# Own rows' projection and MLP as unsplit fp32 matmuls in bands of 32 rows, from 20 tile places, in a streaming encoder layer

### Which function is being tuned?

```python
x = x + jnp.concatenate([att, ml], axis=-1) @ p['w_out']        # (rows, 2048) @ (2048, 2048)
hn = rms_norm(x, p['norm2_w'])
x = x + jnp.square(jax.nn.relu(hn @ p['w_up'])) @ p['w_down']   # 2048 -> 8192 -> 2048
```

### Which lines change?

The own rows' matmuls read the raw fp32 tiles. The 96 rows are three groups of 32; block g (512 output columns) of row group r goes to the 32-partition band (3g + r) mod 4 of PSUM, so that 12 matmuls of 32 stationary columns make a tile and go round the four bands. Splits, their buffers and their semaphores go; x_out and y are laid out by bands on the host. The MLP goes by 4 groups of 2048 hidden columns. Raw tiles have 20 places in a plain ring, nine of them over x_parts, and a place is free when TensorE has read it. Loads of the first five B tiles (before: four) stand between stage A's last quarters. The last head's K_ tile runs first, then MK, MV and V_ together, quarter of k by quarter of k; its evacuations and convolution follow stage A.

```diff
+LAST_WIDE = (K_, MK, MV, V_)
+LAST_ORDER = [(K_, q) for q in range(4)] + [(n, q) for q in range(4) for n in (MK, MV, V_)]
...
+GROUPS = D_FF // D_MODEL
+MLP = [(kind, f, k) for kind, f in ((UP, 0), (UP, 1), (DOWN, 0), (UP, 2), (DOWN, 1), (UP, 3), (DOWN, 2), (DOWN, 3)) for k in range(KT)]
...
+def band_of(g, r):
+    return (ROW_GROUPS * g + r) % BANDS
...
-RING_A, RING_M, RING_X = 4, 1, 6
+RING_A, RING_M, RING_X = 4, 2, 9
+PLACES_B = [Z_SLOT, M_SLOT, M_SLOT + 1, 2, 3, *(X_SLOT + i for i in range(4)), 1, X_SLOT + 4, X_SLOT + 5, 0,
+            *(X_SLOT + i for i in range(6, RING_X)), W_SLOT, W_SLOT + 1, G_SLOT, R_SLOT]
+RING_B = len(PLACES_B)
...
-BETWEEN_QUARTERS = {LATE + 2: 0, LATE + 5: 1, LATE + 8: 2, LATE + 10: 3}
+BETWEEN_QUARTERS = {LATE - 12: 0, LATE - 8: 1, LATE - 4: 2, LATE + 8: 3, LATE + 10: 4}
...
             def load(b):
+                if b < RING_B:
+                    first_free(slot_of(b))
+                else:
+                    tenant_used(b - RING_B)
...
-                    sp.wait_ge(b_lo_ready, 2 * (split_of(tenant_before(b)) + 1))
...
-            def three_passes(out, hi, lo, half, cols, start, stop):
-                for n_, (x, part) in enumerate(((hi, 0), (hi, 1), (lo, 0))):
-                    last = nc.tensor.matmul(out, x, b_half(part, half)[:, cols], start=start and n_ == 0, stop=stop and n_ == 2)
-                return last
...
+            def rows_block(b, g, stationary, bank, first, end):
+                for r in range(ROW_GROUPS):
+                    last = nc.tensor.matmul(psum[band(band_of(g, r)), bank + g, :], stationary(r), raw(b)[:, g * BLOCK:(g + 1) * BLOCK],
+                                            start=first, stop=end, skip_group_check=True)
+                return last
+
+            def rows_tile(b, stationary, bank, first, end, by_block=None):
+                for g in range(4):
+                    if b == B_TILES - 1:
+                        pe.wait_ge(x_loaded[g], 32)
+                    elif g == 0:
+                        pe.wait_ge(raw_loaded[slot_of(b)], load_count(b))
+                    last = rows_block(b, g, stationary, bank, first, end)
+                    if by_block is not None:
+                        last.then_inc(by_block, 1)
+                if by_block is None:
+                    last.then_inc(b_used, 1)
...
             up(0)
-            for f in range(1, BLOCKS):
+            for f in range(1, GROUPS):
                 up(f)
                 down(f - 1)
-            down(BLOCKS - 1)
+            down(GROUPS - 1)
...
-            def split_rows(i, sides=(0, 1)):
-                b = place_of(i)
-                act.wait_ge(raw_loaded[SLOT_OF[b]], load_count(b))
-                for half in (2 * i + side for side in sides):
...
-                    nc.scalar.activation(b_half(0, half), raw(b)[:, half % 2 * HALF:(half % 2 + 1) * HALF],
-                                         ACT.Copy).then_inc(b_hi_ready, 1)
...
             last_head = HEADS - 1
-            split_mix(1, slice(HEADS, 2 * HEADS - 1))
-            split_rows(0)
-            silu(last_head)
             qk(last_head)
-            decay_sums(last_head)
+            evacuate(last_head, MK)
+            evacuate(last_head, MV)
+            evacuate(last_head, V_)
             scores_taken(0)
+            for g in (2, 0, 1, 3):
+                unused = band(band_of(g, ROW_GROUPS))
+                dve.wait_ge(wide_taken, wide_of(last_head, {0: MK, 1: MV, 2: K_, 3: V_}[g]) + 1)
+                nc.vector.memset(psum[unused, g, :], 0.0).then_inc(bands_clear, 1)
+            conv(last_head)
```

More of the change, by code:

```diff
@@ L70, with wide_order, beside @@
 STREAM, ORDER, AT = [None], [], {}
-LAST_TWO = ((0, 0), (0, 1), (1, 0), (0, 2), (1, 1), (0, 3), (1, 2), (1, 3))
+LAST_WIDE = (K_, MK, MV, V_)
+LAST_ORDER = [(K_, q) for q in range(4)] + [(n, q) for q in range(4) for n in (MK, MV, V_)]
+BESIDE = ([(n, q) for n in (MK, K_) for q in range(4)]
+          + [(MV, 0), (MV, 1), (V_, 0), (MV, 2), (V_, 1), (MV, 3), (V_, 2), (V_, 3)])
+def wide_order(h):
+    return LAST_WIDE if h == HEADS - 1 else WIDE
+def beside(h, n, q):
+    return BESIDE[LAST_ORDER.index((n, q))] if h == HEADS - 1 else (n, q)
 def weave():
     for h in range(HEADS):
-        for n in WIDE:
+        for n in wide_order(h):
             t, own = len(STREAM), []
@@ L91, in weave @@
                 STREAM.append(e)
[L92 to L95, removed]
+            if h == HEADS - 1:
+                if n == LAST_WIDE[-1]:
+                    ORDER.extend((STREAM.index((h, m)), q) for m, q in LAST_ORDER)
                 continue
@@ L127 @@
 BLOCK = 4 * P
-BLOCKS = D_FF // BLOCK
-B_TILES = MLP_AT + 2 * FT
-B_SPLIT = KT + 2 * FT
+GROUPS = D_FF // D_MODEL
+UP, DOWN = "up", "down"
+MLP = [(kind, f, k) for kind, f in ((UP, 0), (UP, 1), (DOWN, 0), (UP, 2), (DOWN, 1), (UP, 3), (DOWN, 2), (DOWN, 3)) for k in range(KT)]
+assert GROUPS == 4 and len(MLP) == 2 * FT
+B_TILES = MLP_AT + len(MLP)
 SAMPLE_KEYS = PAST // 4
@@ L301, in build @@
         lam_p = gcol[:, 0:2, 0:DQK]
-        with nc.sbuf_tensor("raw_m", [P, RING_M, TILE], f32) as raw_m, nc.sbuf_tensor("b_five_hi", [P, HALF], f32r) as b_five_hi:
+        with nc.sbuf_tensor("raw_m", [P, RING_M, TILE], f32) as raw_m:
             pass
@@ L326, in build @@
             pass
[L327 to L334, removed]
+        with (nc.sbuf_tensor("raw_r", [P, TILE], f32) as raw_r, nc.sbuf_tensor("x2", [P, D_MODEL], f32) as x2,
+              nc.sbuf_tensor("xn_T", [P, KT, P], f32) as xn_T, nc.sbuf_tensor("hid", [P, D_MODEL], f32) as hid,
+              nc.sbuf_tensor("relu", [P, 2, BLOCK], f32) as relu, nc.sbuf_tensor("hid_T", [P, 2, KT, P], f32) as hid_T,
+              nc.sbuf_tensor("ssq", [P, 8], f32) as ssq, nc.sbuf_tensor("rstd2", [P, 4], f32) as rstd2):
             pass
@@ L470, in raw, with signals_by_block, used_count, mlp_tile @@
         def raw(b):
-            s = SLOT_OF[b]
+            s = slot_of(b)
             if s < RING_A:
                 return raw_a[:, s, :]
[L474 to L477, removed]
+            if s in (G_SLOT, Z_SLOT, R_SLOT):
+                return {G_SLOT: raw_g[:], Z_SLOT: raw_z[:], R_SLOT: raw_r[:]}[s]
             if s >= W_SLOT:
                 return raw_w[:, s - W_SLOT, :]
-            if s >= N_SLOT:
-                return raw_n[:, s - N_SLOT, :]
-            return raw_x[:, s - X_SLOT, :]
+            if s >= X_SLOT:
+                return raw_x[:, s - X_SLOT, :]
+            return raw_m[:, s - M_SLOT, :]
         def load_count(b):
-            return 16 * SLOT_OF[0:b + 1].count(SLOT_OF[b])
-        def out_bank(g):
-            return psum[0:W, g, :]
+            return 16 * (b // RING_B + 1)
+        def signals_by_block(b):
+            if b < MLP_AT:
+                return MIX[b] == (ROWS, KT - 1)
+            kind, f, k = MLP[b - MLP_AT]
+            return k == KT - 1 and (kind == UP or f == GROUPS - 1)
+        ROW_TILES = [b for b in range(B_TILES) if b >= MLP_AT or MIX[b][0] == ROWS]
+        def used_count(b):
+            return sum(not signals_by_block(a) for a in ROW_TILES if a <= b)
+        def mlp_tile(kind, f, k):
+            return MLP_AT + MLP.index((kind, f, k))
         norm1_loaded = sem("norm1_loaded")
@@ new lines, in tenant_used, with load @@
+            def tenant_used(b):
+                if b < MLP_AT and MIX[b][0] != ROWS:
+                    sp.wait_ge(direct_done, DIRECT.index(MIX[b]) + 1)
+                elif not signals_by_block(b):
+                    sp.wait_ge(b_used, used_count(b))
+                elif b < MLP_AT:
+                    sp.wait_ge(proj_done, 4)
+                else:
+                    sp.wait_ge(up_done, 4 * MLP[b - MLP_AT][1] + 4)
+            def load(b):
+                if b < RING_B:
+                    first_free(slot_of(b))
+                else:
+                    tenant_used(b - RING_B)
@@ L708, in wide_quarter @@
                 s, out = AT[t, q], wide_bank(u)
-                if q == 0 and u > 2:
+                if q == 0 and 2 < u < N_WIDE - 2:
                     pe.wait_ge(wide_taken, u - 1)
@@ L963, in sums_turned @@
                     k = 4 * g + i
-                    last = nc.tensor.transpose(psum[:, 4 + g, i * W:(i + 1) * W], x2[:, k * P:(k + 1) * P], ident[0:W, 0:W])
+                    last = nc.tensor.transpose(psum[:, 4 + g, i * P:(i + 1) * P], x2[:, k * P:(k + 1) * P], ident)
                 last.then_inc(xT_done, 1)
-            def rows_half(i, side, out, hi, lo, first, end):
-                for g in (2 * side, 2 * side + 1):
-                    half = 2 * i + side
-                    if i == B_SPLIT - 1:
-                        pe.wait_ge(last_lo, g + 1)
-                    elif g % 2 == 0:
-                        pe.wait_ge(b_lo_ready, half + 1)
-                    if (i, g) == (KT - 1, 3):
-                        sums_turned(0)
-                    last = three_passes(out(g), hi, lo, half, slice(g % 2 * BLOCK, (g % 2 + 1) * BLOCK), first, end)
```

(192 more changed lines are left out.)

282 lines of the change are left out of this document (79 added, 203 removed).

### What did one profiled run look like?

The page is one execution under the profiler, slowest core; times in us unless marked ns, Lnnn a source line. Parts: engine busy times, 40 slices in busy tenths (PEclk is TensorE's granted clock), DMA queues, the critical chain, the costliest instruction groups (busy, mean ns, idle before and its releaser), DMA issues. The chain is left out here.

```text
span 967.2 us, 12213 instructions; the slowest of 8 cores (960.4 to 967.2 us)
## 1 busy us (share of the span) xinstructions
PE 928.2 (96%) x4571; PEld 707.8 (73%) x4571; DVE 699.1 (72%) x1073; ACT 573.2 (59%) x877; POOL 21.2 (2%) x55
## 2 busy tenths in 40 slices
PE   6999999999999999999998899999999999999998
PEld 5988788777778888888885576677776666666665
DVE  6988855676576554546458599988888778778877
ACT  7766654446445343434345588777777666666665
POOL 1010100000000000000000000000000000000000
PEclk9999999999999999999999999999999999999999
DMA  8887762656555333606179999999999999999994
GB/s 264 263 230 218 171 176 77 139 170 150 153 146 157 90 82 99 172 1 183 45 241 332 345 333 338 336 346 332 343 342 337 326 339 345 335 343 341 339 341 159
DMA packets 58523, 229.22 MB, mean 237 GB/s; under 512 B 6992, under 2 KB 7632, under 8 KB 39040
## 3 DMA queue, kind: packets, MB, share of 16 engines
q1 hardware_dynamic: 56928, 224.55, 72.1%
q0 software_dynamic: 1248, 3.67, 3.2%
q10 hardware_dynamic: 288, 0.22, 0.1%
HBM read 227.05 MB, written 1.37 MB: 236 GB/s over the span
## 5 line engine op out<-in xcount | busy, mean ns | idle before, releaser
L718 PE MATMUL psum<-x_parts,w_hi 128*128 128x512 f32 x896 | 279.9, 393 | 0.2 <-DVE k_T L1604 0.2
L1103 ACT ACTIVATE w_hi<-raw_a 128x512 fp32r<-128x512 f32 (+1 forms) x228 | 140.7, 625 | 204.1 <-PE psum L718 170.7
L1456 DVE TENSOR_TENSOR w_lo<-raw_a,w_hi 128x512 fp32r<-128x512 f32 (+1 forms) x228 | 153.8, 684 | 138.8 <-ACT w_hi L1103 138.4
L718 PEld LDWEIGHTS psum<-x_parts,w_hi 128*128 128x128 f32 x896 | 165.8, 188 | 33.0 <-DVE k_T L1604 0.4
L718 PE MATMUL psum<-x_parts,w_lo 128*128 128x512 f32 x448 | 175.0, 391 | 0.0
L718 PEld LDWEIGHTS psum<-x_parts,w_lo 128*128 128x128 f32 x448 | 84.1, 188 | 18.2
L957 PE MATMUL psum<-b_first,mix_hi 128*96 128x512 f32 x224 | 70.1, 394 | 0.0
L1849 DVE TENSOR_TENSOR b_first<-raw_x,b_first 128x1024 fp32r<-128x1024 f32 x47 | 57.2, 1218 | 0.0
L957 PE MATMUL psum<-b_first,hid_hi 128*96 128x512 f32 x168 | 52.5, 393 | 0.0
L1362 ACT ACTIVATE b_first<-raw_x 128x1024 fp32r<-128x1024 f32 x47 | 49.3, 1049 | 1.6 <-PE psum L957 1.6
L957 PEld LDWEIGHTS psum<-b_first,mix_hi 128*96 128x96 f32 x224 | 35.9, 162 | 15.6 <-DVE b_four L1849 0.4
(11 more groups left out here) (362 smaller groups left out, 1824.0 us busy)
## 6 DMA issues: line engine op xcount, KB each, us to landing
raw_a<-in_proj SPq DMA_DIRECT2D x224, 256.0 KB, 5.0
raw_x<-in_mlp SPq DMA_DIRECT2D x52, 1024.0 KB, 33.2
raw_a<-in_mlp SPq DMA_DIRECT2D x34, 1024.0 KB, 33.5
raw_n<-in_mlp SPq DMA_DIRECT2D x16, 1024.0 KB, 33.2
raw_m<-in_mlp SPq DMA_DIRECT2D x9, 1024.0 KB, 33.2
raw_a<-in_core SPq DMA_DIRECT2D x8, 1024.0 KB, 11.1
raw_x<-in_core SPq DMA_DIRECT2D x8, 1024.0 KB, 10.6
raw_g<-in_mlp SPq DMA_DIRECT2D x8, 1024.0 KB, 33.0
```

Of the source, the lines that this page charges most:

```text
L718: last = nc.tensor.matmul(one_bank(u), stationary, x[:, k, 0:SEQ], start=start, stop=stop)
L1103: nc.scalar.activation(w_hi[:, s % 4, 0:n_], raw_quarter(s)[:, 0:n_], ACT.Copy).then_inc(hi_ready, 1)
L1456: nc.vector.tensor_tensor(w_lo[:, s % 4, 0:n_], raw_quarter(s)[:, 0:n_], w_hi[:, s % 4, 0:n_].bitcast(f32), ALU.subtract).then_inc(lo_read ...
```

### How long did it take before?

| | |
|---|---|
| time, median of 3 runs | 972.97 us (971.36 to 975.1) |
| the profiled execution's own time | 969.02 us |
| its span, slowest core | 967.2 us (cores 960.4 to 967.2) |
| PE busy | 928.2 us (96%), 4571 matmul records |
| PEld busy | 707.8 us (73%) |
| DVE busy | 699.1 us (72%) |
| ACT busy | 573.2 us (59%) |
| bytes moved | 229.22 MB, mean 237 GB/s |
| chain that ended last | DMA 21%, PE 18%, DVE 5%, ACT 1% |

### Did it help?

New time over old: 1.0061, so slower.

The changed kernel took 979.1 us (median of 9 runs, 977.91 to 980.97). Its ratio to the kernel before, run beside it, is 1.0061, 95% interval 1.0046 to 1.0075: 6 us slower, where 20 us less was forecast. (Ratios here leave disturbed executions out; the medians of some experiments hold such executions, so the experiments are compared by their ratios.) The cores' spans are 969.4 to 976.9 us, and the profiled core is the slowest.

The account below looks back on a forecast made before the run. From about 500 us the kernel was taken as bound by its tile stream. An earlier start moves the last byte from near 953 to near 943; 4.5 us of rest make the span 948, and about 5 more give 953 us, range 944 to 966.

Parts of the forecast that it names:

- twenty places hold the backlog of 10 to 14 tiles: Tile ring: its twenty places were to hold the expected backlog of 10 to 14 tiles waiting for TensorE.
- An earlier start of 6 to 8 us: Around the projections' end: x_parts places free about 23 us before it instead of 13, saturated stretch 6 to 8 us earlier.
- one more tile (3 us): Between the last projection quarters: five tile loads instead of four, worth 3 us of stream.
- A rest of 4.5 us behind the last byte: Kernel's end: three banded matmuls (0.9), one addition (0.7) and the store (2.7) remain, 4.5 us where 14 stood before.
- TensorE keeps up at 2.65 us a tile: Tile matmuls from about 583: three rounds over four bands take 2.65 us a tile, under the stream's 3.08.
- The rival that the forecast named: TensorE: weight changes between bands make a round 1.03 us, a tile 3.1, end about 990 us; slower overall had 0.08.
- 5 us from the span to the timed runs: Whole kernel: the timed runs were taken to lie about 5 us above the span.

### Why was the prediction wrong?

The forecast was 953 us, from a stream that starts earlier, a shorter rest behind its last byte and a TensorE that keeps up. The measured time was 979.1 us.

**The main cause: the stream of tiles stopped for 12 us.** In the changed kernel SyncE waited 28 us (510.1 to 538.1) at the 19th of the 20 tile places, which opens only when the last head's mLSTM output is ready, and the transfers moved 2 GB/s from 530 to 540. The kernel before waited 2 us at the same gate. With the two gated places left out the same kernel took 0.9933 (0.991 to 0.9957) of the kernel before instead of 1.0061, a gain of some 12 us, which is the length of the hole. The failed step is the sentence that twenty places hold the backlog of 10 to 14 tiles. It counted places and took each to be open once its tile had been read; for a place in its first round another wait holds (`first_free` in the diff, for these two the last head's output), and all loads stand in one order behind it.

**Why the gate came late.** The output was ready 30.7 us after the last projection matmul, 20.8 before the change. With the last head's evacuations and convolution back in stage A it took 26.5 us; with its scores, weights and values also put ahead of most of the sample's scores and of two projection tiles on TensorE, and VectorE's steps ordered to match, 19.2 us (on another chip). So 4 us are the steps moved out of stage A and 7 us are the order of work behind it. The last projection matmul (start, duration) and the instruction that writes the output (durations in ns, start), after and before:

```profile
507.22 0.39 PE L672 MATMUL psum<-x_parts,w_lo 128*128 128x512 f32 x1
L1614 DVE TENSOR_TENSOR ah<-psum,dabs x1: 259/259/259, 537.9 to 537.9; 128x96 f32<-128x96 f32 x1
506.92 0.39 PE L718 MATMUL psum<-x_parts,w_lo 128*128 128x512 f32 x1
L1719 DVE TENSOR_TENSOR ah<-psum,dabs x1: 257/257/257, 527.7 to 527.7; 128x96 f32<-128x96 f32 x1
```

Neither of these two kernels was faster than before (1.0041 and 1.0029): in both the old stage A started the stream later (125 and 10 GB/s from 480 to 500, against 261). The new stage A with that order of work was not run.

**An earlier start of 6 to 8 us, and one more tile (3 us).** Right in kind, 3 us short of the 10 in all. At 520 us the changed kernel was some 7 us of stream ahead, and with the old order of the last tiles 2.7 MB were missing again in 480 to 500.

**A rest of 4.5 us behind the last byte.** Mis-sized, the second step that failed. The last byte was put at 953 by reading a mean share of 0.28 over 950 to 960 as full transfers for 2.8 us, and the rest was taken to go from 14 to 4.5 us with the splitting gone. But the share fell off slowly: the last tile of the kernel before landed at 957.9, 9.3 us before its end. In the changed kernel the share falls at 963 by the same reading, and the end is at 976.9: 14 us still. The last tile landed at 969.6, 7.3 us before the end, so without the splitting 2 us were saved and not 9.5. The times to landing of the last two loads, before (the later one issued at 932.4) and after (at 944.3), the smaller number being the later load's:

```profile
DMA to landing us min/median/max: 25.5/26.2/27.0
DMA to landing us min/median/max: 25.3/26.4/27.4
```

The changed kernel's stretches at the end (length, busy time of PE, PEld, DVE, ACT and POOL, granted clock, transfer share, GB/s):

```profile
960.00:962.00 2.00, 0.00 (x0) 0.00 (x0) 0.00 (x0) 0.00 (x0) 0.00 (x0) 1.00 0.83 330
964.00:966.00 2.00, 2.00 (x25) 0.61 (x19) 0.00 (x0) 0.00 (x0) 0.00 (x0) 1.00 0.21 83
966.00:969.00 3.00, 3.00 (x32) 1.07 (x28) 0.00 (x0) 0.00 (x0) 0.00 (x0) 1.00 0.06 24
969.00:971.00 2.00, 2.00 (x24) 0.79 (x20) 0.03 (x1) 0.00 (x0) 0.00 (x0) 1.00 0.00 1
```

and the end of its chain of waits:

```profile
927.89 34.12 DMA raw_x<-in_mlp
962.14 10.47 PE psum L919 x94
972.64 0.69 DVE x L1811
```

TensorE stood idle from 960 to 962 beside transfers at 330 GB/s, since the tile that it wanted was not whole. It landed at 962.0, and by then all but 0.6 MB of the stream had moved; yet the three tiles behind it landed only at 964.5, 967.0 and 969.6. From 966 to 969 the share is 0.06, one engine of sixteen, at 24 GB/s; a sixteenth of a tile would take that engine 2.7 us (an estimate from these two numbers), which is about the distance of the landings. TensorE reads the four tiles in 10.5 us, to 972.6; the additions and the store make the rest. In the kernel without the gated places, with its loads held so that four tiles and not some eleven were under way, the last tile landed 7.6 us before the end, and 7.2 us with the deep queue; so what makes that engine late stays open. In the kernel before the lag of five tiles was another one: TensorE waited for a split until 946.65 and then worked without a stop to 961.65, while the last tiles landed (949.2, 952.8, 955.2) and were split at once. The Trainium skill, "DMA: Bandwidth & Descriptors", section "Two DMAs through the same engine are not ordered", says that nothing orders transfers across the 16 engines; this trace agrees, with one engine still at work from 966 to 969 when the others were done.

**TensorE keeps up at 2.65 us a tile.** Right. At a granted clock of 1.00 two tiles (48 records) took 5.29 us in the changed kernel's chain of waits, 2.65 us each, under the 3.08 us of a tile in the stream. The rival that the forecast named, 3.1 us a tile by weight changes between bands, did not happen. The Trainium skill, "TensorE: Matmul & The Clock Gate", section "Measured speedup vs the span model", lets matmuls in different column tiles run side by side at a cost of about 4 ns for each; this trace agrees that they overlap: three rounds of four took 2.65 us, 0.88 us a round, and twelve matmuls of 0.88 us one after the other would have been 10.6 us (an estimate from that round).

**The sum.** Forecast span 948; plus 12 for the hole and 9 for the rest (14 against 4.5, by the forecast's reading): 969, where 976.9 was measured. The remaining 8 us are about what three smaller terms leave: a lead of 7 us instead of 10, 0.9 MB more bytes (230.12 against 229.22 MB, 2.7 us of stream if all of them fall in it), and the stream's return at 300 GB/s in 540 to 560 (2 us). The forecast then added 5 us from the span to the timed runs; measured were 2.2 (979.1 and 976.9), which hides 3 us of the miss.

### What carries over to other kernels?

Where a kernel is bound by a stream that is issued in one order, list for every place of the ring what opens it the first time, with its time in the trace; one late place stops all the loads behind it, and leaving it out of the first round can be worth more than its space. Work taken off engines that did not bound the stage brings nothing. Measure what remains behind a stream from the landing of whole tiles and not from the fall of the transfer share: here the last tile landed 6 us after the share had fallen, and the reader still had four tiles before it when all but 0.6 MB had moved.

### What did the runs show of the hardware that was not expected?

On one chip the granted clock was lower in most runs of the banded form than in those of the kernel before. In the profiled run of the changed kernel without the two gated places the cores' mean clocks were 0.964 to 0.996, and those of the kernel before on that chip, with all eight cores at work as well, about 0.998. On core 3 of the former the rows read:

```profile
600.00:700.00 100.00, 100.00 (x756) 28.64 (x752) 8.59 (x12) 5.51 (x10) 0.00 (x0) 0.81 1.00 339
800.00:900.00 100.00, 100.00 (x920) 31.01 (x916) 7.48 (x11) 2.52 (x4) 0.00 (x0) 1.00 1.00 338
```

A clock of 1.00 is the 2.4 GHz level; 0.81 is neither it nor 1.2 GHz (0.50). At 0.81 two tiles took 6.44 us, 3.22 us each, longer than the stream's 3.08, so that TensorE fell behind; back at 1.00 it took 2.65 and was still busy all the time up to the last tile. That core ended at 958.4 us, and core 4, at a mean clock of 0.994 and waiting for transfers, at 958.2: little was lost here, but at 0.81 the margin over the stream is gone. The Trainium skill, "TensorE: Matmul & The Clock Gate", section "Seeing it yourself", tells of a peak-current limit at 13/16 of the clock once three cores of a die run dense matmuls. The 0.81 agrees with that figure; the condition is not borne out, as the kernel before kept 0.998 with eight cores at work, and in the run without the gated places cores 4 and 5 kept 0.994 and 0.996 while cores 6 and 7 of the same die had 0.964. Nor is it the banded form alone: with the loads held so that four tiles are under way, and the same matmuls, the profiled cores had 0.995 to 1.000, and on another chip the kernel before itself had 0.949 to 0.977. Which property of a kernel brings the lower clock on was not tried.
